# Experts' rows scattered by turned one-hots in hi and lo parts, with the gates applied in the addition

**Profiler page.** How to read it: one execution, slowest core, us unless ns; L and a number is a source line. 1 busy time by engine, 2 the same in 40 slices (tenths; PEclk the granted TensorE clock), 3 DMA queues, 4 the chain that set the end, 5 groups by cost and what they waited for, 6 DMA issues and landing times.

```text
span 1825.0 us, 25458 instructions
## 1 busy us (share of the span) xinstructions
PE 1752.5 (96%) x9985; PEld 1511.0 (83%) x9985; DVE 1339.4 (73%) x1153; ACT 1032.1 (57%) x909; POOL 36.3 (2%) x73
## 2 busy tenths in 40 slices
PE   6999998999989999989999999999999999999995
PEld 6788998999887899978888888878878788788784
DVE  4655646544475456479888888888898888988984
ACT  4344434433344434438776767767677777677671
POOL 3000000000010000000000000000000000000000
PEclk9899999999998999979999999999999999999998
DMA  8342553655543335339999989999999999899982
GB/s 255 119 138 79 172 168 101 218 188 184 168 150 97 114 125 186 128 135 370 395 370 353 377 310 366 371 346 376 335 348 366 363 353 379 312 369 376 335 332 94
DMA packets 250848, 470.88 MB, mean 258 GB/s; under 512 B 9666, under 2 KB 101924, under 8 KB 250772
## 3 DMA queue, kind: packets, MB, share of 16 engines
q1 hardware_dynamic: 248436, 462.03, 71.4%
q0 software_dynamic: 2336, 7.78, 1.6%
HBM read 468.60 MB, written 1.06 MB: 257 GB/s over the span
## 4 chain that ended last, share of the span: by engine, by line
PE 93%; DVE 3%; ACT 2%; issue 1%; DMA 1%; SPq 0%; POOL 0%; DVEq 0%; POOLq 0%; ACTq 0%
PE PS L769 16%; PE PS L770 16%; PE PS L771 16%; PE PS L1214 11%; PE PS L1215 11%; PE PS L1219 11%; PE PS L765 3%; PE PS L1257 2%; PE PS L962 1%; PE PS L1199 1%; PE PS L1060 1%; PE PS L1009 1%; PE PS L1048 1%; ACT SPH L1429 1%; PE PS L980 0%
## 5 line engine op out<-in xcount | busy, mean ns | idle before, releaser
L1718 DVE TENSOR_TENSOR SPL<-RAW,SPH 128x2048 fp32r<-128x2048 f32 (+2 forms) x105 | 233.8, 2229 | 157.8 <-ACT SPH L1429 157.3
L1214 PE MATMUL PS<-SPH,XGH 128*128 128x512 f32 x672 | 269.8, 401 | 0.0
L1215 PE MATMUL PS<-SPL,XGH 128*128 128x512 f32 x672 | 262.3, 390 | 0.0
L1429 ACT ACTIVATE SPH<-RAW 128x2048 fp32r<-128x2048 f32 (+2 forms) x105 | 195.3, 1864 | 85.2 <-PE PS L771 76.2
L769 PE MATMUL PS<-XTH,SPH 128*128 128x256 f32 x816 | 234.4, 287 | 3.5 <-DVE XTL L1718 2.1
L770 PE MATMUL PS<-XTL,SPH 128*128 128x256 f32 x816 | 232.5, 285 | 0.0
L771 PE MATMUL PS<-XTH,SPL 128*128 128x256 f32 x816 | 232.3, 285 | 0.0
L1219 PE MATMUL PS<-SPH,XGL 128*128 128x512 f32 x672 | 180.0, 390 | 0.0
L769 PEld LDWEIGHTS PS<-XTH,SPH 128*128 128x128 f32 x816 | 158.5, 194 | 6.0 <-DVE XTL L1718 2.9
L770 PEld LDWEIGHTS PS<-XTL,SPH 128*128 128x128 f32 x816 | 158.4, 194 | 0.4
L771 PEld LDWEIGHTS PS<-XTH,SPL 128*128 128x128 f32 x816 | 158.2, 194 | 0.0
(11 more groups left out here) (269 smaller groups left out, 3743.9 us busy)
## 6 DMA issues: line engine op xcount, KB each, us to landing
R1a_flat<-in_moe_w_dram SPq DMA_DIRECT2D x56, 1024.0 KB, 7.2
R1b_flat<-in_moe_w_dram SPq DMA_DIRECT2D x56, 1024.0 KB, 7.2
R3a_flat<-in_moe_w_dram SPq DMA_DIRECT2D x56, 1024.0 KB, 7.1
R3b<-in_moe_w_dram SPq DMA_DIRECT2D x56, 1024.0 KB, 7.6
R2a<-in_moe_w_dram SPq DMA_DIRECT2D x56, 1024.0 KB, 7.5
R2b<-in_moe_w_dram SPq DMA_DIRECT2D x56, 1024.0 KB, 7.7
RAW<-in_ffn_w_dram SPq DMA_DIRECT2D x33, 1024.0 KB, 5.3
RAW<-in_w_in_dram SPq DMA_DIRECT2D x28, 1024.0 KB, 5.2
```

Source lines behind the costliest of these rows:

```text
L1214: mm(dst, XGH[:, t, s], WH[:, i, :], start=(t == 0), stop=False)
L1215: mm(dst, XGH[:, t, s], WL[:, i, :], start=False, stop=False)
L1429: return a.activation(dst, src, ACT.Copy)
L1718: return v.tensor_tensor(dst, src, hi, ALU.subtract)
```

**Timings so far.**

| | before |
|---|---|
| median of 3 runs | 1831.53 us |
| the profiled execution's own time | 1827.22 us |
| its span in the profile | 1825.0 us |
| TensorE matmul busy | 1752.5 us (96%) |
| TensorE weight load busy | 1511.0 us (83%) |
| VectorE busy | 1339.4 us (73%) |
| ScalarE busy | 1032.1 us (57%) |
| granted TensorE clock, mean | 0.978 |
| TensorE's share of the chain that ended last | 93% |

**Computes.**

```python
def _swiglu(h, w1, w3, w2):
    return (jax.nn.silu(h @ w1) * (h @ w3)) @ w2

def _moe(h, router, w1, w3, w2):
    b, s_len, d = h.shape
    t = h.reshape(-1, d)
    logits = (t @ router).astype(jnp.float32)
    top_val, top_idx = lax.top_k(logits, TOP_K)
    gates = jax.nn.softmax(top_val, axis=-1)
    gate_full = jnp.sum(jax.nn.one_hot(top_idx, N_EXPERTS, dtype=jnp.float32) * gates[..., None], axis=1)
    out = jnp.zeros_like(t)
    for e in range(N_EXPERTS):
        out = out + gate_full[:, e:e + 1].astype(t.dtype) * _swiglu(t, w1[e], w3[e], w2[e])
    return out.reshape(b, s_len, d)
```

**Modification.** The scatter multiplies by turned 0/1 one-hots (`ONET`, fp32r, turned once for a pair of experts) in place of turned gated one-hots. The expert's rows are parted into hi and lo (ScalarE rounds, VectorE subtracts), so each scatter is two fp32r matmuls in place of one of full precision. The gate of each token is applied by VectorE in the addition. One buffer (`YH`, `YL`) holds first the one half of the columns and then the other, so the second half is parted between the scatters; at the end of the last expert the second half has a place of its own. On VectorE the first two additions come ahead of the subtraction of the next w1 piece. The core of the diff:

```diff
@@ TensorE
-                def scatter(n, i):
-
+                def scatter(n, m, x, i, last_step=False):
+
+                    half, b = i // 2, i % 2
+                    if b == 0:
+                        pe.wait_ge(y_lo, n * 2 + (half + 1))
                     if i == 0:
-                        after(pe, y_act, n + 1)
-                        after(pe, y_dve, n + 1)
-                        pe.wait_ge(gatedT_done, n + 1)
+                        pe.wait_ge(onet_done, m + 1)
                     if i == 3:
                         after(pe, scatter_done, n * 4 + 1)
-                    half, b = i // 2, i % 2
-                    mm(PS[:, SCATTER_BANKS[i], :], GATEDT[:, b * P:(b + 1) * P],
-                       YE[:, half * HALF:(half + 1) * HALF], start=True, stop=True).then_inc(scatter_ready, 1)
-
-                def turn_gates(n, earlier):
-
-                    pe.wait_ge(gated_done, n + 1)
+                    for k, part in enumerate(y_parts(half, last_step)):
+                        last = mm(PS[:, SCATTER_BANKS[i], :], ONET[:, x, b, :], part, start=(k == 0), stop=(k == 1))
+                    last.then_inc(scatter_ready, 1)
+
+                def turn_ones(n, earlier):
+
                     if earlier:
                         after(pe, scatter_done, (n - 1) * 4 + 2)
-                    for b in range(TB):
-                        last = turn(PS[:, 5, b * P:(b + 1) * P], GATED[:, b, :])
-                    last.then_inc(gatedT_ready, 1)
+                    for x in range(PAIR):
+                        for b in range(TB):
+                            c = (x * TB + b) * P
+                            last = turn(PS[:, 5, c:c + P], ONES[:, b, x * P:(x + 1) * P])
+                    last.then_inc(onet_ready, 1)
...
                     if earlier:
-                        scatter(n - 1, 0)
-                        scatter(n - 1, 1)
-                        scatter(n - 1, 2)
+                        scatter(n - 1, *before, 0)
+                        scatter(n - 1, *before, 1)
                     up("a", 1, k, x)
                     up("b", 1, k, x)
                     if earlier:
-                        scatter(n - 1, 3)
-                    down("a", k - 1, n, True, False)
-                    turn_gates(n, earlier)
+                        scatter(n - 1, *before, 2)
+                        scatter(n - 1, *before, 3)
+                    down("a", k - 1, n, True, False, earlier=earlier)
+                    if x == 0:
+                        turn_ones(n, earlier)
                     down("b", k - 1, n, True, False)
@@ ScalarE
                     silu(k)
+                    if rows_of is not None:
+                        act.wait_ge(scatter_ready, rows_of * 4 + 2)
+                        take_half(rows_of, 1)
                     if ahead:
                         split1("b", k + 1)
...
-                    a.activation(YE[:, 0:HALF], PS[:, 0, :], ACT.Copy).then_inc(y_act, 1)
+                    high(y_parts(half, last_step)[0], PS[:, half, :]).then_inc(y_hi, 1)
@@ VectorE
-                    v.tensor_tensor(z, z, PS[:, SCATTER_BANKS[i], :], ALU.add).then_inc(scatter_done, 1)
+                    v.scalar_tensor_tensor(out=z, in0=PS[:, SCATTER_BANKS[i], :], scalar=pick(gate, e, b), in1=z,
+                                           op0=ALU.mult, op1=ALU.add).then_inc(scatter_done, 1)
...
                         take_turned(k - 1)
+                    if added is not None:
+                        add_rows(*added, 0)
+                        take_half(added[1], 1)
+                        add_rows(*added, 1)
                     if ahead:
                         split1("a", k + 1)
-                    if added is not None:
-                        for i in range(3):
-                            add_rows(added, i)
-                    if ahead:
                         split1("b", k + 1)
                     hidden(k)
                     if added is not None:
-                        add_rows(added, 3)
+                        add_rows(*added, 2)
+                        add_rows(*added, 3)
...
-                def take_half(n):
-
-                    after(dve, w2_used["b"], n * STEPS + STEPS)
-                    v.tensor_copy(YE[:, HALF:D], PS[:, 1, :]).then_inc(y_dve, 1)
-
-                def expert(e, n, base, earlier, ahead=True, made=None, besides=None):
+                def take_half(n, half, last_step=False):
+
+                    dve.wait_ge(y_hi, n * 2 + (half + 1))
+                    hi, lo = y_parts(half, last_step)
+                    low(lo, PS[:, half, :], hi).then_inc(y_lo, 1)
+
+                def expert(e, n, earlier, ahead=True, made=None, besides=None):
                     k0 = n * STEPS
-                    gated_rows(e, n, base)
```

More of the change, by code:

```diff
@@ L349, in hybrid_encoder @@
         small_at = turned_at + 2 * FE
-        small = over("small", [P, 2 * FE + 4 * P + D], F32, "RAW", small_at)
+        small = over("small", [P, 2 * FE], F32, "RAW", small_at)
         SIL, HID = small[:, 0:FE], small[:, FE:2 * FE]
-        GATED = small[:, 1024:1280].rearrange("p (b s) -> p b s", b=TB)
-        GATEDT = small[:, 1280:1536]
-        YE = small[:, 1536:2560]
+        ONES = over("ONES", [P, TB, PAIR * P], F32, "RAW", PIECE)
+        ONET = over("ONET", [P, PAIR, TB, P], F32R, "RAW", small_at + 2 * FE)
+        YH = over("YH", [P, HALF], F32R, "RAW", small_at + 2 * FE + PAIR * TB * P)[:]
+        YL = over("YL", [P, HALF], F32R, "RAW", small_at + 2 * FE + PAIR * TB * P + HALF)[:]
         assert small_at + 2560 == SLOTS * PIECE
@@ L470, in hybrid_encoder @@
         experts_added = sem("experts_added")
-        gated_done = sem("gated_done")
         gather_ready = sem("gather_ready")
@@ L474, in hybrid_encoder @@
         gather_lo = sem("gather_lo")
[L475 to L478, removed]
+        onet_ready = sem("onet_ready")
+        onet_done = sem("onet_done")
+        y_hi = sem("y_hi")
+        y_lo = sem("y_lo")
         scatter_ready = sem("scatter_ready")
@@ L486, in hybrid_encoder, with y_parts @@
         block = ctx.enter_context(nc.Block())
+        def y_parts(half, last_step):
+            if last_step and half == 1:
+                return S3H["a"][:, 0:HALF], S3L["a"][:, 0:HALF]
+            return YH, YL
         GATHER_BANKS = (2, 3, 5, 7)
@@ L777, in _ @@
             pe.sem_inc(gather_ready, 1)
-            pe.sem_inc(gatedT_ready, 1)
+            pe.sem_inc(onet_ready, 1)
             pe.wait_ge(iden_ready, 1)
@@ L1227, in turn_hidden, with down @@
                     last.then_inc(turned_ready, 1)
-                def down(c, k, n, first, final, last_step=False):
+                def down(c, k, n, first, final, last_step=False, earlier=True):
                     after(pe, lo2[c], k + 1)
@@ L1233, in down @@
                         after(pe, turned_done, k + 1)
-                        if first:
-                            after(pe, y_act, n)
-                            after(pe, y_dve, n)
+                        if first and earlier:
+                            pe.wait_ge(y_lo, n * 2)
                     WH, WL = (S1H, S1L) if last_step else (S2H, S2L)
@@ L1263, in turn_gates @@
+                    last.then_inc(scatter_ready, 1)
+                def turn_ones(n, earlier):
                     if earlier:
                         after(pe, scatter_done, (n - 1) * 4 + 2)
-                    for b in range(TB):
-                        last = turn(PS[:, 5, b * P:(b + 1) * P], GATED[:, b, :])
-                    last.then_inc(gatedT_ready, 1)
-                def expert(n, x, earlier, pairs_gathered=None, next_gather=None, besides=None):
-                    k0 = n * STEPS
[L1272 to L1277, removed]
+                    for x in range(PAIR):
[3 more added lines that the diff above has]
+                    last.then_inc(onet_ready, 1)
@@ L1278, in expert @@
+                def expert(n, m, x, earlier, next_gather=None, besides=None):
+                    k0 = n * STEPS
+                    before = (m - 1, 1) if x == 0 else (m, 0)
+                    if x == 0:
+                        pe.wait_ge(gather_hi, m * 4 + 4)
+                        pe.wait_ge(gather_lo, m * 4 + 1)
+                    up("a", 0, k0, x, m * 4 + 4 if x == 0 else None)
                     if earlier:
@@ L1321, in expert, with conclude @@
                     later(k0 + (STEPS - 1), next_gather)
-                def conclude(n):
+                def conclude(n, m, x):
                     k = n * STEPS + (STEPS - 1)
@@ L1329, in conclude @@
                     for i in range(4):
-                        scatter(n, i)
+                        scatter(n, m, x, i, True)
                 def pair(p, first=False, final=False, besides=None):
-                    expert(p * PAIR, 0, not first, p)
-                    expert(p * PAIR + 1, 1, True, None, None if final else p + 1, besides)
+                    expert(p * PAIR, p, 0, not first)
```

(71 more changed lines are left out.)

**Forecast.** TensorE, busy 80 of 80 us in the experts' stretch, was taken to set the time. Shorter scatters save 11.2 us over seven experts, the turns and the end nothing: 1820.5 us, 8 times in 10 between 1816 and 1828.

**Effect.** New time over old: 0.9929, so faster.

The changed kernel took 1817.65 us (median of 6 runs, 1817.01 to 1820.35) against 1830.51 us (6 runs) of the kernel before beside it: a ratio of 0.9929, 95% interval 0.9916 to 0.9942. That is 12.9 us saved, by the interval between 10.6 and 15.4 us.

A forecast was written before the change was run, and what follows sets the result against it.

The forecast's parts named there:

- The price of a scatter: TensorE, experts' stretch: an expert's four scatters fall from 3.44 to about 1.84 us, 11.2 us for seven experts.
- The turns count for nothing: TensorE's turns before the scatter: turned one-hots are as many as the turned gates, so nothing moves there.
- The end counts for zero: Behind the last expert: parting halves starts scatters some 1.5 us later, shorter scatters roughly give it back; counted as zero.
- VectorE's later subtraction reaches no one: Next w1 piece's low part on VectorE: starts about 2.1 us later, still leaves about 5 us before TensorE reads it.
- VectorE's work came out about even: VectorE, experts: gains a low part for each half, loses the gated rows, about even.
- The way to the slower side: Weight buffers freed later, loads slip, TensorE waits 2.3 us twice per expert: 32 less 11 gained, about 1852 us; slower 0.06.

**Why the prediction was right.**

The main cause is TensorE's time in the scatter. Between ScalarE's first take of an expert's sums and its last, the stretch that holds seven of the eight experts' scatters, TensorE was idle for 1.9 of 856.27 us before and 1.9 of 844.66 us after, at the full clock; and a scatter as two fp32r matmuls held it for 0.45 us where one full-precision matmul held it for 0.86 us. With the full-precision matmul put back alone, the kernel took 1831.22 us, the time of before (ratio 0.9998); with the lo parts' matmuls left out of the changed kernel instead, it took 1810.81 us.

- **The price of a scatter.** The prediction read 3.44 us an expert before and 1.84 us after from the spacing of starts, 11.2 us for seven experts. The trace of after has 1.80 us, and the stretch with the scatters of seven experts became 11.61 us shorter (856.27 to 844.66 us). This step held, 0.4 us short.
- **The turns count for nothing.** This held as part of a bundle: with all but the matmul form left as changed, the stretch was 856.22 us against 856.27 us before.
- **The end counts for zero.** The sum held, its terms did not: 20.13 us before and 20.15 us after, from the last expert's sums to the span's end. The prediction let the last scatters begin some 1.5 us later and had their shorter matmuls give that back. The first of them began 1.38 us after the sums were taken, against 0.79 us before, so only 0.6 us later. The last addition ended 4.88 us after the take, against 5.19 us, so 0.3 us earlier. The final normalization then waits for the load of its parameters and began at nearly the same distance, 11.95 us against 11.99 us. That the end came out at zero is in part luck.
- **VectorE's later subtraction reaches no one.** This held. The subtraction of the next w1 piece moved 1.92 us back, where the prediction had about 2.1 us. TensorE first read the piece 6.9 us after it was done, where the prediction left about 5 us. The second half's lo part was ready 3.1 us before TensorE loaded weights for it. VectorE's work came out about even, as said: 739.9 us busy in the stretch before and 740.6 us after. With the additions put behind the subtraction again, the stretch stayed at 844.58 us and the kernel took 1819.19 us.
- **The way to the slower side** (later subtractions, later loads, TensorE waiting a subtraction's length twice for each expert, 1852 us) did not come about. Until the last expert's last step TensorE's matmuls wait for no lo part of the weights, and the one wait there is 0.3 us, as before the change. With the lo parts of the scatters left out the stretch shrank by a further 6.43 us, so up to that much the loads and VectorE did not hold it.
- **The size.** Forecast were 1820.5 us, measured 1817.65 us. The forecast started from the first three runs of the kernel before (1831.53 us); over all six its median is 1.0 us lower (1830.51 us). The difference of the medians is 12.9 us, with an interval of 10.6 to 15.4 us. The trace accounts for 11.6 us of it. Another 0.4 us lies outside the span: the time of an execution exceeds its span by 2.1 to 2.2 us in 13 runs of the kernel before and by 1.7 to 1.8 us in the 6 runs of the changed one, and no run shows why. Whether the remaining 0.9 us is more than the spread of the runs is not settled.

The Trainium skill bears on the ratio of the two forms. Its page "FP8 and Floating Point Precision", section "TensorE Precision Notes", says that true fp32 takes four passes through the array. The trace agrees nearly: 0.86 us for one full-precision matmul of 512 columns against 0.227 us for one of the rounded type is a factor of 3.8.

**What to carry to other kernels.**

Where one operand of a full-precision matmul is exact in the rounded type (a 0/1 one-hot), part the other into hi and lo: two fast matmuls replace one that costs nearly four (0.45 us for 0.86 us here), and a real-valued factor that spoils the exact operand, here the gate, can move into an addition that has to be made anyway. It paid in full where TensorE had no idle time and the engines that part the operand had some; behind the last expert, where TensorE waits 1.4 us for the parted rows, the same four scatters brought the end no nearer (20.13 and 20.15 us from the sums to the end). Read both from the stretch in question, and price a matmul by the distance between starts, not by its recorded length. Then check that the extra parting is ready before the matmul's turn comes.

**What the runs showed beyond that.**

- A full-precision matmul of 512 columns stands in the trace as two records of 0.59 us each (64 records for 32 scatters), which overlap: the scatter held TensorE for 0.86 us, not for 1.18 us.
- The addition with a gate for each token, a product and a sum in one instruction reading PSUM, is recorded at 0.74 us where the plain addition took 0.69 us; four of them in a row took 2.73 us.
- ScalarE's first take of an expert's sums came at 948.60, 950.49, 952.44, 953.02 and 953.50 us in the five profiles. Three of these kernels (the changed one at 950.49 us, the one with hi parts alone at 952.44 us, the one with the additions put back at 953.02 us) do the same work up to that point. A difference of some microseconds between two spans is therefore no sign of an effect in the experts, while the stretch from first to last take repeated to 0.1 us between kernels with the same TensorE work (856.27 and 856.22 us, 844.66 and 844.58 us).
- The spread goes with TensorE's granted clock ahead of the experts: over the first 200 us its mean was 0.97 of the full level in the profile that came to this point first (the kernel before), 0.96 in the changed kernel's and 0.95 in the other three, while from 940 to 1780 us it was 1.00 in all five. The single runs of the changed kernel go the same way, from 1817.01 us at a mean clock of 0.977 to 1820.35 us at 0.974. That the clock is all of the spread is not shown.
